# A hybrid attention and matrix-memory block on 8 cores: the norm factor moves from the activations to the projections, and the start of the program is reordered

## The chip, the cores and the metric

The program runs on the 8 cores of one Trainium2 chip. Every core has its own engines (TensorE for matmuls, VectorE, ScalarE, GpSimd, and SyncE, which issues the DMAs), its SBUF and its PSUM, and they share the HBM. In the profile's words PE is TensorE, PEld its weight loads, DVE is VectorE, ACT is ScalarE, POOL is GpSimd and SP is SyncE. All cores get the same program with different data and do not talk to each other. The metric is the device time of the slowest core in microseconds.

## What is computed

The reference, cut to what matters:

```python
u = rmsnorm(x) * pre_norm_w                     # x: (2048, 1024)
proj = u @ w_in                                 # 4616 columns
sb_q, sb_k, sb_v, sb_z, ml_q, ml_k, ml_v, ml_o, ml_z, ml_i, ml_f = split(proj)
# group A: stick-breaking attention, 8 heads of 64, strictly causal
y_sb = head_rmsnorm(stick_breaking(sb_q, sb_k, sb_v)) * silu(sb_z)
# group B: mLSTM, 4 heads of 128, after a causal convolution of 4 taps
ml_q, ml_k = split(silu(causal_conv(concat(ml_q, ml_k))))
y_ml = head_rmsnorm(sigmoid(ml_o) * mlstm(ml_q, ml_k, ml_v, ml_i, ml_f)) * silu(ml_z)
h = x + rmsnorm(concat(y_sb, y_ml) @ w_out)
out = h + sigmoid(h @ ple_w_gate + b) * (p @ ple_w_up)
```

The norm is `x * rsqrt(mean(x*x) + eps)`, one factor for each token (called rstd here), times one weight for each of the 1024 channels (pre_w). Everything is float32.

## The kernel before

Each core owns 256 of the 2048 tokens (16 runs of 16) as queries and computes keys and values of all tokens for itself. The tokens come in 8 groups of 256. The float32 products are made of three matmuls each: every operand is split into a rounded high part and the low rest (`w_hi`, `w_lo`, `u_hi`, `u_lo`), and a projection job sums high by low, low by high and high by high over 8 blocks of 128 channels, 24 matmuls in all. 128x256 of weights is a "w tile"; each is loaded in two halves, its high part is made by ACT (L836), its low part half by DVE, half by POOL (L440), in four pieces of two channel blocks. Four slots hold weight tiles, so tile n is loaded when the last job on tile n - 4 is done.

The program is a sequence of slots t, with one projection job in each, and every engine's program is written out slot by slot. Slots 0 to 3 make the attention queries (`sbq`, tiles 0 and 1), slots 4 to 7 the mLSTM queries (`mlq`, tiles 2 and 3), with 64 more columns for the tokens that the convolution needs. Then, from `T_ML` = 8, come 8 mLSTM groups of 8 slots: two jobs of values and gates (`mlv`, tile 4), four of keys (`mlk`, one for each head, tiles 5 and 6), two more of values (tile 7). From `T_SB` = 72 come 8 attention groups of 8 slots: `sbv` twice over two slots each, then `sbk` four times. From slot 136 come the gate projections and the tail: output projection, residual, embedding.

What belongs to a group follows its jobs at fixed distances. A key job of slot t is copied out of PSUM in slot t + 1 (`evacuate`), convolved there (`first_tap` on ACT L908, three taps on DVE L1177), goes through silu a slot later, and is split (L1192 on DVE, L1573 on POOL). The gates' running sums and maxima are a chain of small steps over PE and DVE (`gate_step`). `ML_SCORE` = 9 slots after its group's first the scores of a unit start on PE (L647), weighted by DVE (`ml_weigh`, L1289 to L1300); `ML_AV` = 11 after it their product with the values (`ml_values`, L665), which DVE adds to the state in `ml_sum` (L1314). The product uses two PSUM banks, so the next unit's product waits until `ml_sum` has read them.

The norm is applied to the activations, before the split. Rows of x are loaded (L469), squared and summed by ACT (`square_rows`, L813), turned into rstd by POOL, spread over all partitions by PE transposes (`statistics`, L617) and copied to `rstd_bc` by DVE (L1103). With them DVE scales the transposed activations, `stage`, in place (`prep_scale`, L1112), ACT makes the high part (`prep_high`, L821), POOL the low one (`prep_low`, L1564). So `statistics`, `prep_scale`, `prep_high`, `prep_low` lie in a chain ahead of every group's first job. At the program's start two rows of x and the constants are loaded first, then the own activations (`stage`, 128x2560), then the weights.

Two PSUM banks (`proj`) serve all projection jobs in turn: job j waits until job j - 2 has been read out.

## Time and profile before

| | us |
|---|---|
| median of 3 runs | 761.93 (759.38 to 777.54) |
| profiled execution, slowest core's span | 757.2 |
| spans of the 8 cores in it | 749.8 to 757.2 |
| PE busy | 675.7 (89%) |
| DVE busy | 575.7 (76%) |
| ACT busy | 385.2 (51%) |
| POOL busy | 343.5 (45%) |
| DMA | 62.86 MB, mean 83 GB/s |

A busy share is time in which at least one instruction of the engine runs; matmuls are pipelined and overlap, so PE at 89% is not PE at its peak. In a row of the trace, the text in square brackets is the idle time ahead of the instruction and what ended it.

### The profile page before, as it was taken

To read this page: it belongs to the slowest core of one execution; us is meant where nothing else is said; L and a number is where in the kernel's file an instruction comes from. 1 tells how busy PE (TensorE), PEld (TensorE's weight loads), DVE (VectorE), ACT (ScalarE), POOL (GpSimd) and SP (SyncE) were. 2 spreads that over 40 slices of the span, in tenths; PEclk is the share of its full clock that TensorE was granted. 3 is DMA by queue.
4 is the path that set the end of the run, shared out by engine and by line. 5 is a ranking of instruction groups with operands and counts; after the bars stand their busy time and mean duration, and the time that the engine had idled before them with its cause. 6 is when DMAs were issued, how large, how long until landed. Compare 5 with 4: busy or idle time off the path is not lost.

```text
span 757.2 us, 17452 instructions; the slowest of 8 cores (749.8 to 757.2 us)
## 1 busy us (share of the span) xinstructions
PE 675.7 (89%) x4947; PEld 641.2 (85%) x4947; DVE 575.7 (76%) x1446; ACT 385.2 (51%) x885; POOL 343.5 (45%) x367
## 2 busy tenths in 40 slices
PE   0577699999898989897899999999999999998997
PEld 0476689899898989896698888898999989998997
DVE  2757768787978797879868989897776757757774
ACT  3766665353535354445435545554544536566561
POOL 1535542222222132325425768676665637755650
PEclk9989899999999999998989999999999999999999
DMA  8985620101010110133210100110101015643911
GB/s 240 280 259 149 220 85 2 57 1 58 1 57 2 57 30 30 56 108 109 65 56 1 31 28 23 35 53 6 57 1 58 4 55 170 192 128 115 321 66 57
DMA packets 48556, 62.86 MB, mean 83 GB/s; under 512 B 2896, under 2 KB 44112, under 8 KB 47824
## 3 DMA queue, kind: packets, MB, share of 16 engines
q1 hardware_dynamic: 48464, 61.75, 26.2%
q8 instruction: 44, 0.72, 0.4%
q14 instruction: 48, 0.39, 0.2%
HBM read 60.70 MB, written 1.05 MB: 82 GB/s over the span
## 4 chain that ended last, share of the span: by engine, by line
PE 52%; DVE 24%; issue 12%; ACT 4%; DMA 3%; SPq 3%; DVEq 1%; POOL 1%; ACTq 0%; POOLq 0%
PE proj L607 39%; DVE stage L1112 5%; DVE conv_out L1177 4%; PE bank L680 3%; DVE acc L1314 3%; DMA w_in<-w_tiles 2%; DVE pml L1300 2%; PE bank L708 2%; DMA stage<-x_groups 2%; PE bank L665 2%; DVE w_lo L440 1%; SPq L486 1%; PE bank L729 1%; DVE pml L1293 1%; PE bank L696 1%
## 5 line engine op out<-in xcount | busy, mean ns | idle before, releaser
L607 PE MATMUL proj<-w_hi,u_lo 128*128 128x256 f32 (+2 forms) x592 | 193.6, 327 | 2.3 <-DVE u_lo L1496 1.2
L607 PE MATMUL proj<-w_lo,u_hi 128*128 128x256 f32 (+2 forms) x592 | 186.2, 315 | 0.0
L607 PE MATMUL proj<-w_hi,u_hi 128*128 128x256 f32 (+2 forms) x592 | 186.2, 315 | 0.0
L607 PE MATMUL proj<-u_hi,w_lo 128*128 128x256 f32 x512 | 151.5, 296 | 4.5 <-DVE vml L1158 4.5
L1564 POOL TENSOR_TENSOR u_lo<-stage,u_hi 128x512 fp32r<-128x512 f32 x68 | 88.4, 1300 | 137.8 <-ACT u_hi L821 137.8
L607 PE MATMUL proj<-u_lo,w_hi 128*128 128x256 f32 x512 | 146.6, 286 | 0.0
L607 PE MATMUL proj<-u_hi,w_hi 128*128 128x256 f32 x512 | 146.4, 286 | 0.0
L607 PEld LDWEIGHTS proj<-w_hi,u_lo 128*128 128x128 f32 x592 | 117.7, 199 | 9.4 <-issue 4.5
L607 PEld LDWEIGHTS proj<-w_hi,u_hi 128*128 128x128 f32 x592 | 116.9, 197 | 5.7
L607 PEld LDWEIGHTS proj<-w_lo,u_hi 128*128 128x128 f32 x592 | 117.2, 198 | 4.5
L607 PEld LDWEIGHTS proj<-u_hi,w_lo 128*128 128x128 f32 x512 | 99.8, 195 | 5.1 <-issue 5.0
L607 PEld LDWEIGHTS proj<-u_lo,w_hi 128*128 128x128 f32 x512 | 99.7, 195 | 0.0
L607 PEld LDWEIGHTS proj<-u_hi,w_hi 128*128 128x128 f32 x512 | 99.4, 194 | 0.0
L440 POOL TENSOR_TENSOR w_lo<-w_in,w_hi 128x512 fp32r<-128x512 f32 (+1 forms) x46 | 65.2, 1438 | 55.0 <-ACT w_hi L836 55.0
L1112 DVE SCALAR_TENSOR_TENSOR stage<-stage,vec,rstd_bc 128x256 f32<-128x256 f32 (+1 forms) x144 | 85.0, 634 | 4.9 <-DMA stage<-x_groups 4.0
L1600 POOL TENSOR_TENSOR a_parts<-lb,a_parts 128x480 fp32r<-128x480 f32 (+7 forms) x64 | 54.0, 844 | 68.4 <-DVE a_parts L1359 68.4
L1177 DVE SCALAR_TENSOR_TENSOR conv_out<-conv_in,vec,conv_out 128x256 f32<-128x256 f32 x108 | 65.7, 608 | 9.7 <-ACT conv_out L908 1.4
L821 ACT CAST u_hi<-stage 128x512 fp32r<-128x512 f32 x68 | 41.7, 613 | 42.3 <-DVE stage L1112 42.1
L1593 POOL TENSOR_TENSOR sp_lo<-sp_f,sp_hi 128x480 fp32r<-128x480 f32 (+7 forms) x64 | 56.7, 886 | 7.1 <-DVE sp_hi L1340 7.1
L954 ACT ACTIVATE sp_f<-bank 128x480 f32<-128x480 f32 (+7 forms) x64 | 25.5, 399 | 61.9 <-PE bank L682 52.8
L836 ACT CAST w_hi<-w_in 128x512 fp32r<-128x512 f32 (+1 forms) x92 | 50.5, 619 | 11.6 <-DMA w_in<-w_tiles 11.6
L665 PE MATMUL bank<-vml,pml 128*128 128x130 f32 x288 | 39.0, 282 | 19.1 <-DVE acc L1314 18.7
(200 smaller groups left out, 1450.1 us busy)
## 6 DMA issues: line engine op xcount, KB each, us to landing
w_in<-w_tiles SPq DMA_DIRECT2D x46, 512.0 KB, 6.1
stage<-x_groups SPq DMA_DIRECT2D x16, 1024.0 KB, 6.0
x_in<-x_rows SPq DMA_DIRECT2D x16, 512.0 KB, 7.2
gate_raw<-w_tiles SPq DMA_DIRECT2D x4, 1024.0 KB, 18.0
x_in<-x_own_rows SPq DMA_DIRECT2D x3, 512.0 KB, 7.1
stage<-x_own_t SPq DMA_DIRECT2D x1, 1280.0 KB, 11.0
stage<-x_own_only SPq DMA_DIRECT2D x1, 1024.0 KB, 5.7
x_res<-x_own_rows SPq DMA_DIRECT2D x1, 1024.0 KB, 12.5
```

What stands on the lines that cost most here:

```text
L440: return engine.tensor_tensor(low, raw, high.bitcast(F32), ALU.subtract)
L607: mm = pe.matmul(o, stationary(a, k), moving(b, k), start=(k == 0 and i == 0), stop=(k == depth - 1 and i == 2))
L665: mm = pe.matmul(ml_av[i][:, tile, :], pml[:, kb % 2, h, a, tile * P:(tile + 1) * P], vml[g % 2][:, b, c, h, :], start=first, stop=(m == 2 ...
L680: pe.matmul(z_ps[n % 2][:, i, js], ksb[:, 2 * p + i, b * P:(b + 1) * P], q[:, 2 * p + i, js], start=(i == 0 and m == 0), stop=False, skip_ ...
L821: nc.scalar.copy(prep_target(n, 0)[:, ks, :], stage[:, ks, 0:prep_width(n)]).then_inc(S["u_hi_done"], 1)
L836: nc.scalar.copy(high, raw).then_inc(S["w_hi_done"], 1)
L954: nc.scalar.activation(sp_f[s][:, :, js], z_ps[n % 2][:, :, js], ACT.Exp).then_inc(S["e_done"], 1)
L1112: op = nc.vector.scalar_tensor_tensor(out=stage[:, k, 0:width], in0=stage[:, k, 0:width], scalar=pre_w[:, k:k + 1], in1=prep_rstd(n), op0= ...
L1177: op = nc.vector.scalar_tensor_tensor(out=dst, in0=src, scalar=conv_w[:, chunk, j:j + 1], in1=dst, op0=ALU.mult, op1=ALU.add)
L1564: nc.gpsimd.tensor_tensor(prep_target(n, 1)[:, ks, :], stage[:, ks, 0:prep_width(n)], prep_target(n, 0)[:, ks, :].bitcast(F32), ALU.subtra ...
L1593: nc.gpsimd.tensor_tensor(sp_lo[s][:, :, js], sp_f[s][:, :, js], sp_hi[s][:, :, js].bitcast(F32), ALU.subtract)\
L1600: nc.gpsimd.tensor_tensor(a_lo[s][:, :, js], lb[n % RING_LB][:, :, js], a_hi[s][:, :, js].bitcast(F32), ALU.subtract)\
```

## The change

1. **Where the norm is applied.** `prep_scale` is gone. The activations of the 8 mLSTM and 8 attention groups are split as they come. The channel weights pre_w go into weight tiles 4 to 11 as they are split (`pre_weighted`): ACT multiplies while it makes the high part, one instruction for each channel block in place of one for two; a piece whose low part POOL makes also needs the raw tile scaled (another ACT instruction for each block), a piece of DVE's is one `scalar_tensor_tensor` for each block. The own tokens (tiles 0 to 3 and 12 to 17) have pre_w applied to the activations by ACT and DVE instead. The token's rstd is applied as a projection leaves PSUM: in the `evacuate` of the values as a scale for each partition, on keys and mLSTM queries as a product with `rstd_bc` on DVE.
2. **Who reads PSUM.** `mlq`, `mlk` and `sbk` jobs are now read out by DVE. An `sbk` job is scaled into `k_tmp` first, ACT makes the high part of that, and DVE the low part at the end of the slot (`sb_keys_low`); a new semaphore, `sbk_done`, holds the scores. The copy of the convolution's last three columns goes from ACT to DVE.
3. **The attention queries** stay in four PSUM banks of their own (`bank` 0 to 3, through `job_bank`) until slots 10 to 13, where they are scaled, split into high and low and (slot 20, four DMAs) doubled onto the other 64 partitions.
4. **The start.** SP loads the own activations and tile 0 in alternating halves, then tile 1, one constant block, the own rows, tiles 2 and 3, the first group's activations. Engines have the first 8 slots written out in this order. Jobs wait for weights and activations piece by piece. The rest of the constants comes at slot 5. The rows of x of group g are loaded and squared a group ahead (`ROWS_AT`, `RSTD_AT`), five rather than all 19 before the first unit's weights.
5. **One slot later**: convolution, silu, key split, gates, scores and products of the mLSTM groups (`ML_SCORE` 10, `ML_AV` 12). In PE's program the gate steps stand behind the slot's job, not ahead of it.
6. **Layouts**: weight tiles and the groups' activations (`stage_g`) lie without gaps, so that a load writes 4 or 8 KB in one run for each partition, before it was 1 KB.

The diff, cut:

```diff
-ML_SCORE, ML_AV, ML_ACC = 9, 11, 11
+ML_SCORE, ML_AV, ML_ACC = 10, 12, 12
...
-        add(p, "sbq", p=p, w=[p // 2])
+        add([(p // 2 * 2, 0, KT // 2), (p // 2 * 2 + 1, KT // 2, KT)], "sbq", p=p, w=[p // 2])
...
+W_LOAD_AT, W_SPLIT_AT = {n: -2 for n in range(W_SLOTS)}, {0: -2, 1: -2, 2: -2, 3: -2, 4: -2, 5: -2, 6: -2, 7: -2}
...
+EARLY_PIECES = {8: [(5, 0), (5, 1)], 9: [(5, 2), (5, 3)], 10: [(6, 0), (6, 1)], 11: [(6, 2), (6, 3)], 12: [(7, 0), (7, 1)],
+                13: [(7, 2), (7, 3)]}
+
+
+LOW_ON_DVE = {0: (0, 1, 2), 1: (0, 1), 2: (0, 1, 2, 3), 3: (0, 1), 4: (0, 1, 2, 3)}
...
+def pre_weighted(n):
+
+    return W_MLV <= n < W_ZO
...
+PREP_AT = {0: -2, 1: -2, 2: 10}
+for _n in range(3, len(PREPS)):
+    PREP_AT[_n] = T_ML + 8 * (_n - 2) + (2 if _n <= GROUPS else 1)
...
+RSTD_AT = [4, 4, 8, 12] + [T_ML + 8 * (g - 1) + 1 for g in range(2, GROUPS)]
+ROWS_AT = {T_ML + 8 * (g - 1) - 4: g for g in range(2, GROUPS)}
+ROW_BUFS, EARLY_ROWS = 5, 5
...
+        if pre_weighted(n) and on_dve(n, piece):
+            for k in range(2 * piece, 2 * piece + 2):
+                raw, high, low = w_parts(n, k)
+                op = engine.scalar_tensor_tensor(out=low, in0=raw, scalar=pre_w[:, k:k + 1], in1=high.bitcast(F32),
+                                                 op0=ALU.mult, op1=ALU.subtract)
+            return op
...
+        stage_at = {9: [2]}
+        for n in range(3, len(PREPS)):
+            stage_at.setdefault(PREP_AT[n - 1] + PREP_PIECES, []).append(n)
...
+        sp.dma_start(vec[:], vectors).then_inc(S["vec_loaded"], 16)
+        load_own(0)
+        load_raw(0, [0])
+        load_own(1)
+        load_raw(0, [1])
+        load_raw(1)
+        sp.dma_start(cst[:, 0:P], consts[:, 0:P]).then_inc(S["ident_loaded"], 16)
...
+            if t == 4:
+                load_rows(3)
+                load_rows(4)
...
+            if t == 9:
+                load_rows(5)
+                load_rows(6)
+            if t == T_ML + 12:
+                double_queries()
...
+                    for w in job["w"]:
+                        if FIRST_USE[w] == j:
+                            weight_piece_split(pe, w, k // 2)
...
+            if PREPS[n][0] in ("own_halo", "own"):
+                for k in range(2 * piece, 2 * piece + 2):
+                    op = nc.scalar.activation(prep_target(n, 0)[:, k, :], prep_source(n)[:, k, :], ACT.Copy, scale=pre_w[:, k:k + 1])
+            else:
+                ks = slice(2 * piece, 2 * piece + 2)
+                op = nc.scalar.copy(prep_target(n, 0)[:, ks, :], stage_g[:, ks, :])
...
+                if pre_weighted(n):
+                    for k in range(2 * piece, 2 * piece + 2):
+                        raw, high, low = w_parts(n, k)
+                        op = nc.scalar.activation(high, raw, ACT.Copy, scale=pre_w[:, k:k + 1])
+                        if not on_dve(n, piece):
+                            op = nc.scalar.activation(raw, raw, ACT.Copy, scale=pre_w[:, k:k + 1])
+                else:
+                    raw, high, low = w_parts(n, slice(2 * piece, 2 * piece + 2))
+                    op = nc.scalar.copy(high, raw)
...
+        first_tap(0, JOBS[mlq_jobs[0]])
+        first_tap(1, JOBS[mlq_jobs[1]])
+        conv_silu(0, 0)
         for piece in range(PREP_PIECES):
-            prep_high(0, piece)
-        act.wait_ge(S["vec_loaded"], 32)
-        for t in range(-1, T_END):
+            prep_high(1, piece)
+        w_high(4)
+        first_tap(2, JOBS[mlq_jobs[2]])
+        conv_silu(1, 1)
+        square_rows(3)
+        square_rows(4)
...
-        def prep_scale(n, piece):
-
-            kind, g = PREPS[n]
-            dve.wait_ge(S["stage_loaded"], 16 * (n + 1))
-            dve.wait_ge(S["stat_read"], g + 3 if kind == "ml" else 2)
-            width = prep_width(n)
-            for k in range(2 * piece, 2 * piece + 2):
-                op = nc.vector.scalar_tensor_tensor(out=stage[:, k, 0:width], in0=stage[:, k, 0:width], scalar=pre_w[:, k:k + 1],
-                                                    in1=prep_rstd(n), op0=ALU.mult, op1=ALU.mult)
...
+            elif kind == "mlk":
+                g, h = job["g"], job["h"]
+                dve.wait_ge(S["stat_read"], g + 3)
+                own_tally.wait(halo_kept[h])
+                op = nc.vector.tensor_tensor(conv_in[:, h, HALO:HALO + GT], o[:, 0:GT], rstd_bc[:, g * GT:(g + 1) * GT], ALU.mult)
...
+                op = nc.vector.scalar_tensor_tensor(out=vml[g % 2][:, t, 1, hs, 0:ML_DIM], in0=o[:, 0:WC].rearrange("p (h d) -> p h d", h=2),
+                                                    scalar=rstd_col[:, col], in1=vml[g % 2][:, t, 0, hs, 0:ML_DIM].bitcast(F32),
+                                                    op0=ALU.mult, op1=ALU.subtract)
...
+                g, p = job["g"], job["p"]
+                op = nc.vector.tensor_tensor(k_tmp[:, p % 2, :], o[:, 0:GT], rstd_bc[:, g * GT:(g + 1) * GT], ALU.mult)
...
+        def queries_scaled(p):
+            dve.wait_ge(S["job_done"], p + 1)
+            dve.wait_ge(S["squares_done"], 3)
+            nc.vector.scalar_tensor_tensor(out=q_tmp[:, p, :], in0=bank[p][:, 0:OWN], scalar=SB_SCALE, in1=rstd_bc[:, SEQ:SEQ + OWN],
+                                           op0=ALU.mult, op1=ALU.mult).then_inc(S["q_scaled"], 1)
...
+        def sb_keys_low(j):
+            p = JOBS[j]["p"]
+            dve.wait_ge(S["high_done"], JOBS[j]["high"])
+            low, high = slice(SB_DIM, P), slice(0, SB_DIM)
+            for h in (2 * p, 2 * p + 1):
+                op = nc.vector.tensor_tensor(ksb[low, h, :], k_tmp[high, p % 2, :], ksb[high, h, :].bitcast(F32), ALU.subtract)
+                low, high = high, low
+            op.then_inc(S["sbk_done"], 1)
...
+            if ci < ML_HEADS:
+                halo = nc.vector.tensor_scalar(conv_in[:, h, 1:HALO], C["ident"][:, 0:HALO - 1], 0.0, None, ALU.mult)
+            else:
+                halo = nc.vector.tensor_copy(conv_in[:, h, 1:HALO], conv_in[:, h, GT + 1:GT + HALO])
+            halo_kept[h] = own_tally.done(halo)
...
+            for j in EVAC_AT.get(t, []):
+                evacuate(j)
+            if t == T_ML:
```

Three places in the engines' programs. The first is ACT in the first mLSTM group, where weight tiles 6 and 7 are split. Before:

```order
L868 CAST vml<-proj 128x2x128
L836 CAST w_hi<-w_in 128x2x256 x4
L813 ACTIVATE x_in,mean_sq<-x_in 128x1024
L821 CAST u_hi<-stage 128x512
L859 ACTIVATE conv_in<-cst 128x3
L864 COPY conv_in<-proj 128x256
L908 ACTIVATE conv_out<-conv_in,vec 128x256
```

ACT in the same group in the changed kernel, from the second half of tile 6 (rows of slots 10 and 11):

```order
L909 ACTIVATE x_in,mean_sq<-x_in 128x1024 [waits rows_loaded1]
L924 CAST u_hi<-stage_g 128x512 [waits stage_loaded]
L942 ACTIVATE w_hi<-w_in,vec 128x256 [waits raw_loaded2_1]
L944 ACTIVATE w_in<-w_in,vec 128x256
L942 ACTIVATE w_hi<-w_in,vec 128x256
L944 ACTIVATE w_in<-w_in,vec 128x256
L942 ACTIVATE w_hi<-w_in,vec 128x256 [waits raw_loaded2_1]
L944 ACTIVATE w_in<-w_in,vec 128x256
```

A tile that took four instructions takes twelve, and the wait for the second group's activations (`stage_loaded`) stands ahead of the second half of tile 6. The second place is DVE in the middle of an mLSTM group. Before:

```order
L1177 SCALAR_TENSOR_TENSOR conv_out<-conv_in,vec,conv_out 128x256 x3
L1112 SCALAR_TENSOR_TENSOR stage<-stage,vec,rstd_bc 128x256 x2
L1314 SCALAR_TENSOR_TENSOR acc<-acc,scal,bank 128x130 x4
L1197 SCALAR_TENSOR_TENSOR gate_sp<-gate_sp,gate_nf 128x8
L1289 TENSOR_TENSOR p_diag<-bank,exps 128x32
```

The same place of the changed kernel, a slot later in the group:

```order
L1341 SCALAR_TENSOR_TENSOR conv_out<-conv_in,vec,conv_out 128x256 x3
L1348 COPY conv_in<-conv_in 128x3
L1285 TENSOR_TENSOR conv_in<-proj,rstd_bc 128x256
L1485 SCALAR_TENSOR_TENSOR acc<-acc,scal,bank 128x130 x4
L1460 TENSOR_TENSOR p_diag<-bank,exps 128x32
```

Ahead of `ml_sum` (the acc row) two scalings of `stage` have gone and one read-out of a key job has come. The third place is DVE in an attention group, one slot with a key job to read out. Before:

```order
L1166 TENSOR_TENSOR ksb<-proj,ksb 64x256
L1167 TENSOR_TENSOR ksb<-proj,ksb 64x256
L1350 TENSOR_TENSOR lb<-lb,bank 128x2x192
L1336 SCALAR_TENSOR_TENSOR sp_f<-sp_f,bank 128x2x192
L1340 CAST sp_hi<-sp_f 128x2x192
L1342 TENSOR_TENSOR lb<-bank,sp_f 128x2x192
L1359 CAST a_parts<-lb 128x2x192
```

In the changed kernel:

```order
L1309 TENSOR_TENSOR k_tmp<-proj,rstd_bc 128x256
L1521 TENSOR_TENSOR lb<-lb,bank 128x2x192
L1507 SCALAR_TENSOR_TENSOR sp_f<-sp_f,bank 128x2x192
L1511 CAST sp_hi<-sp_f 128x2x192
L1513 TENSOR_TENSOR lb<-bank,sp_f 128x2x192
L1530 CAST a_parts<-lb 128x2x192
L1333 TENSOR_TENSOR ksb<-k_tmp,ksb 64x256 x2
```

The bank is freed by the slot's first instruction, and the low halves of the keys come at the slot's end, where they stood at its start.

## Rows read from the trace of the kernel before

**Rows 1.** Cores: span and mean granted TensorE clock.
```profile
core 7: 757.2 us, clock 0.962
```
**Rows 2.** Busy time by stretch of the program (columns in its first line).
```profile
core 7: us, PE busy (x) PEld busy (x) DVE busy (x) ACT busy (x) POOL busy (x), PEclk, DMA share, GB/s
0.00:24.30 24.30, 1.10 (x3) 0.47 (x3) 7.12 (x13) 11.26 (x22) 6.09 (x15) 1.00 0.88 247
24.30:48.00 23.70, 16.37 (x98) 15.61 (x99) 14.74 (x22) 14.65 (x31) 9.95 (x8) 0.86 0.95 284
48.00:71.60 23.60, 17.53 (x102) 16.15 (x101) 18.80 (x27) 15.97 (x34) 14.38 (x16) 0.92 0.53 160
71.60:107.60 36.00, 28.57 (x207) 27.35 (x208) 26.31 (x60) 26.80 (x59) 18.07 (x19) 0.91 0.59 189
107.60:356.00 248.40, 229.40 (x1796) 223.09 (x1794) 204.24 (x660) 113.18 (x264) 63.88 (x71) 0.95 0.12 38
356.00:403.00 47.00, 42.03 (x260) 37.83 (x260) 36.40 (x89) 18.73 (x39) 18.78 (x18) 0.93 0.24 77
403.00:642.90 239.90, 236.38 (x1657) 218.63 (x1656) 193.62 (x438) 121.78 (x293) 155.44 (x165) 1.00 0.13 41
```
**Rows 3.** PE's waits: us in total, times, longest us.
```profile
PE bank L665 <- DVE acc L1314: 18.7, 14, 4.0
PE bank L617 <- POOL rstd_col L1559: 17.6, 6, 11.6
PE proj L607 <- DVE w_lo L440: 10.6, 1, 10.6
```
**Rows 4.** PE in order of time, first group: start us, us, instruction.
```profile
71.62 0.36 PE L607 MATMUL proj<-w_hi,u_lo 128*128 128x264 f32 x1
...
80.46 0.35 PE L607 MATMUL proj<-u_hi,w_lo 128*128 128x256 f32 x1 [0.85 <-DVE vml L1158]
...
83.26 0.28 PE L607 MATMUL proj<-u_hi,w_hi 128*128 128x256 f32 x1
87.15 0.55 PE L607 MATMUL proj<-u_hi,w_lo 128*128 128x256 f32 x1 [3.62 <-DVE vml L1158]
87.50 0.41 PE L607 MATMUL proj<-u_lo,w_hi 128*128 128x256 f32 x1
```
**Rows 5.** PE in order of time: first matmul of the second group.
```profile
107.29 0.49 PE L607 MATMUL proj<-w_hi,u_lo 128*128 128x264 f32 x1
```
**Rows 6.** Instructions by line and shape, span: count, busy us, mean ns, idle before.
```profile
L836 ACT CAST w_hi<-w_in 128x512 fp32r<-128x512 f32 x88 | 48.3, 619 | 11.6 <-DMA w_in<-w_tiles 11.6
L908 ACT ACTIVATE conv_out<-conv_in,vec 128x256 f32<-128x256 f32 x36 | 21.7, 603 | 5.1
L864 ACT COPY conv_in<-proj 128x256 f32<-128x256 f32 x32 | 11.9, 373 | 2.8
L440 POOL TENSOR_TENSOR w_lo<-w_in,w_hi 128x512 fp32r<-128x512 f32 x44 | 62.1, 1433 | 43.8 <-ACT w_hi L836 43.8
L1573 POOL TENSOR_TENSOR kml<-conv_out,kml 128x256 fp32r<-128x256 f32 x32 | 26.0, 814 | 66.0 <-DVE kml L1192 66.0
```
**Rows 7.** DVE by line and shape, 107.6 to 356 us.
```profile
L1112 DVE SCALAR_TENSOR_TENSOR stage<-stage,vec,rstd_bc 128x256 f32<-128x256 f32 x56 | 24.4, 477 | 0.0
```
**Rows 8.** DVE by line and shape, 403 to 642.9 us.
```profile
L1112 DVE SCALAR_TENSOR_TENSOR stage<-stage,vec,rstd_bc 128x256 f32<-128x256 f32 x56 | 40.8, 769 | 0.0
L1166 DVE TENSOR_TENSOR ksb<-proj,ksb 64x256 fp32r<-64x256 f32 x27 | 11.3, 418 | 15.3 <-ACT ksb L885 14.7
```
**Rows 9.** Two shorter stretches, columns as in rows 2.
```profile
12.00:16.00 4.00, 0.70 (x3) 0.18 (x1) 1.65 (x5) 0.18 (x2) 0.73 (x2) 1.00 0.90 211
718.00:720.00 2.00, 2.00 (x19) 2.00 (x18) 1.90 (x2) 1.30 (x5) 0.00 (x0) 1.00 1.02 418
```
**Rows 10.** ACT in order of time, first group: the gates' table load and exp.
```profile
88.25 1.28 ACT L918 ACT_TABLE_LOAD   x1
89.55 0.21 ACT L918 ACTIVATE gate_sp<-gate_nf 128x8 f32<-128x8 f32 x1
```

569 lines of the change are left out of this document (331 added, 238 removed).

## The prediction

> **What bounds the kernel now.** I read the cores first: the slowest spans 757.2 us at a clock of 0.962 [rows 1]. Then the busy times by stretch [rows 2], cut where the stages change: the first mLSTM group begins at 71.62 us, the second at 107.29; both are read off the only job kind with 264 columns [rows 4, 5]. The reader is to see four different kernels in one. From 0 to 48 us the DMA engines are 88% and 95% busy and PE works 17.5 of 48 us. From 48 to 107.6 PE works 46 of 59.6 us. In the mLSTM groups 1 to 7 (107.6 to 356) PE works 229.4 of 248.4 us and DVE 204.2. In the attention groups from 403 on PE works 236.4 of 239.9. Last the waits of PE [rows 3]: statistics 17.6 us and the first weights 10.6, all at the start; and 18.7 us in 14 waits of the values' product for `ml_sum`. So the start is bound by arrivals and by chains, the mLSTM groups by PE with DVE close behind, the attention groups by PE alone.
>
> The time to win is thus at the start. PE needs 24 matmuls a job; from the first at 80.46 to the last at 83.26 they step at 0.12 us [rows 4], 2.9 us in all: eight jobs (four a fifth wider) are some 25 us, and the first group's eight another 23. They take 107.3.
>
> **Part 1, the start and the first group.** No step before the first projection needs a statistic any more; what remains is loads, splits and matmuls. I follow the two things that can end last.
>
> The loads. Ahead of the first group's jobs SP issues the own activations 1.31 MB, tiles 0 to 3 4.19, a constant block 0.07, own rows 1.31, the first group's activations 1.05, tile 4 with its gate columns 1.08: 9.0 MB. Ahead of the second group's activations come also tile 5 (1.05), two rows (1.05), constants (0.27), tiles 6 and 7 (2.10), two rows (1.05), then those activations (1.05): 15.6 MB. Rates in this trace: 284 GB/s in the stretch of the start that is all transfer [rows 2], 418 in the tail, where rows are 8 KB long [rows 9]. The longer runs of the new layout speak for more than 284, eight cores loading at once for little more; I take 300. Transfer starts late by 3.2 us (at 284, the 6.0 MB of the first 24.3 us take 21.1), and the table of gate columns, 32 bytes a run, costs about 1 us (the rate falls to 211 while it passes [rows 9]). Tile 4 is then in at 3.2 + 30 + 1 = 34 us, the second group's activations at 3.2 + 52 + 1 = 56.2 us.
>
> The first eight jobs end at about 39: tile 3 is in at 3.2 + 6.9/0.3 = 26, and two tiles of wide jobs are 14 us of PE behind tile 2 (22.7), with one gap, and the clock low for part of it. So the first mLSTM job starts near 40 in place of 71.6.
>
> The ACT queue. A tile of four casts at 0.62 [rows 6] becomes twelve activations of 256 columns (tile 4, all on DVE: eight). No row shows this instruction. From below it costs what a 256-column copy out of PSUM does (L864), 0.37, from above what the first tap does, 0.60, which like it reads SBUF and scales by a column of `vec` [rows 6]. The first tap also adds a bias, so I take 0.45, and keep both ends. ACT now meets the wait for the second group's activations in slot 10, ahead of the second half of tile 6. Behind it stand, on ACT: the cast of those activations 0.6; tile 6's second half 8 x 0.45 = 3.6; the gates' table load, exp and a like log 1.7 [rows 10]; queries and another cast 1.4; tile 7's first half 1.8; a tap, queries, a cast 1.9; tile 7's second half 3.6. That is 14.6 us; then POOL's last low piece 1.4 [rows 6], the quarter job that waited for it 0.7 and the group's last job 2.9. 56.2 + 19.6 = 76 us is the start of the second group. It was 107.3: a gain of **31.3 us**. PE idles before slots 12 and 14 meanwhile, and its clock will be low after these gaps as it was at 87 us, where a matmul takes 0.41 in place of 0.28 after 3.6 us idle [rows 4]; I count that as hidden in the waits, and it costs some 2 us where it isn't.
>
> Ends of this term. Slow: 247 GB/s and 0.60 give 67.4 + 22.6 = 90, a gain of 17. Fast: at 418 the loads are early, and the ACT queue itself decides: from tile 4 at 25 some 44 activations at 0.37 and 12 us of other work, then 5.0, 59 in all, a gain of 48.
>
> Here a rule speaks against the change. The Trainium skill, "VectorE: DVE Perf Modes", section on the TRN2 errata, says that ScalarE pays a fixed cost for each instruction that reads SBUF, with 224 + columns cycles at 1.2 GHz. By it 512 columns take 0.61, and the trace agrees with 0.62; 256 take 0.40, so a POOL piece goes from 0.61 to 1.6 us. By its 0.40 in place of 0.45 the twenty activations of the sum would be 1 us shorter.
>
> **Part 2, mLSTM groups 1 to 7.** DVE loses 56 `prep_scale` instructions: 24.4 us here, 3.5 a group [rows 7]. It gains four read-outs of 256 columns at 0.42 (as L1166, which reads as many from PSUM [rows 8]), 1.7; the statistics' copy of as many columns, 0.4; and four copies of three columns, for which I put 0.1 each as an estimate. Net 1.0 us less of 29. In the slots ahead of `ml_sum` it is 0.9 less and 0.5 more. ACT loses four copies at 0.37 [rows 6] and the halos and gains two squares of a row, about nothing. So of the 18.7 us of waits I take back only 3: **-3 us**. From below, all of them, and the clock that they cost: -12. New here is PE's wait for statistics at the end of slot 1 of each group. POOL gets to them when DVE has made key split 2 in slot 0. PE's slack: it waited for `ml_sum` in slot 7, then has 4.4 us of slot 7 and 6 of slots 0 and 1, 10.4; DVE has some 2.6 slots of work to that point, at 204.2/56 = 3.6 each 9.5 [rows 2], and POOL 0.8 for the key split [rows 6] and, estimated, 1.1 for three small steps. So it could wait 1 us a group, up to 2 if DVE is late: **+7 to +14** at worst, none if DVE keeps up. I put it at nothing in the sum and keep it as a rival.
>
> **Part 3, attention groups and tail.** DVE loses 40.8 us of scaling for seven preparations [rows 8], 5.8 each, and gains four read-outs a group, 1.7; its 14.7 us of waits for ACT's key copy go [rows 8]. But PE had only 3.5 us idle in 240 [rows 2]. The first attention group (356 to 403) has 5. I take **-2 us** for both. The new wait: the first pair's score in slot 6 needs `sb_keys_low` from the end of DVE's slot 5, where it stood at its start. DVE's slot is 193.6/48 = 4.0 us of work against 5 of PE [rows 2]; where DVE is behind, PE waits up to 1 us, 8 in all. The last preparations move from POOL to DVE, hidden by PE's own 2.9 us jobs; uncovered they would cost 3.5. The weights' pieces of tiles 8 to 11 take 3 us more of ACT each; ACT is busy 18.7 of 47 us there [rows 2], so nothing. Part 3 ends: -6 to +8.
>
> **Sum.** 757.2 - 31.3 - 3 - 2 = 720.9 in the profile's own time. The median of the runs is 4.7 above the profiled span, so 725.6; I say **725**.
>
> **Rivals.**
> - *The loads run faster.* The runs of 4 to 8 KB speak for it (418 [rows 9]); that 284 was seen with 95% busy engines speaks against it. At 400 tile 4 is in at 27, and ACT's queue ends the group at about 62: 757.2 - 45 - 5 + 4.7 = 712. The Trainium skill, "DMA: Bandwidth & Descriptors", "Where 436 GB/s comes from", puts a core's share of HBM at about 358 GB/s; by that the second group starts at 68 and the time is 717. The 418 of the tail lies above it. Chance of this case 0.23.
> - *The waits move into the groups.* Statistics 2 us in seven groups, 14, and no 3 us gained: 742. For it: 10.4 against 11.4 above. Against it: DVE's slots are shorter than before. Chance 0.20, a sixth of it above 746.7.
> - *The start hardly shortens.* If the groups' work behind the start is late by as much as PE is early (ACT and DVE each have some 30 us of work in the first group's eight slots), half the gain is lost: 745 to 757. Chance 0.05.
> - *Slower.* All 64 key jobs are freed by DVE now, 32 of which ACT freed. From the point where DVE lags more than one slot (4.5 us) behind PE, every key job waits for its bank. 52 us more than forecast, 0.8 for each, make it 777. DVE is busy 204 of 248 us before and less after, which speaks against it. Chance 0.04.
> - My forecast 0.48, with 716 to 736 as its own range.
>
> **How the numbers follow.** The bounds of the first term (17 to 48) alone span 708 to 739. The fast rival is inside down to 708, the waiting one up to 742; what is left out is 2 in 10. About 2%, 15 us (746.7 to 777.2), is what a measurement of this kernel tells from no change. Faster by more: 0.48 + 0.23 + 0.17 = 0.88. Within: 0.03 + 0.05 = 0.08. Slower 0.04.
>
> **What would show it.** The first 264-column job near 40 us and the second group's near 76; PE waiting in slots 12 and 14 for w_lo (POOL), ACT waiting for the DMA of `stage_g` at about 56; `w_hi` activations at 0.37 to 0.60; groups 1 to 7 with 34.5 to 35.5 us each, and a wait of `bank<-rstd_col` in them of less than 1 us. Groups from 403 on unchanged at 40. It is wrong if a group from the second on is longer than before, or if the first job is not before 50.

## Result and the profile after

The changed kernel takes 773.36 us, median of 4 runs (770.35 to 792.41), beside 760.65 (758.72 to 777.54) for the kernel before on the same chip: a ratio of 1.018, 95% interval 1.015 to 1.021. It is slower by almost 2%, where 725 and a gain of 5% were forecast. (Executions in which one die ran longer than the other at a lower clock count in no ratio here; without them the medians are 759.4 for the kernel before, 772.8 for the changed one, 758.8 for e1 and 751.0 for e6 below, and of e7, which had two of them, the two others are given.) Here is where the loss lies: first the slowest core and core 7, the one of [rows 1], then the busy time by stretch, with columns as in [rows 2], cut within 0.4 us of these events: first 264-column job, second group's, first attention job, first job of the tail.

```profile
core 6: 772.4 us, clock 0.947
core 7: 762.7 us, clock 0.957
```

```profile
core 6: us, PE busy (x) PEld busy (x) DVE busy (x) ACT busy (x) POOL busy (x), PEclk, DMA share, GB/s
24.30:44.50 20.20, 16.91 (x117) 16.24 (x115) 14.57 (x25) 13.13 (x28) 9.67 (x9) 1.00 0.97 300
44.50:85.50 41.00, 31.13 (x199) 30.01 (x199) 30.54 (x78) 32.85 (x74) 17.27 (x21) 0.79 0.43 139
85.50:344.60 259.10, 238.08 (x1831) 233.02 (x1831) 201.63 (x681) 117.61 (x257) 72.76 (x90) 0.93 0.22 68
344.60:651.50 306.90, 283.18 (x1887) 259.17 (x1886) 223.99 (x499) 145.11 (x345) 168.55 (x174) 0.97 0.12 38
651.50:772.40 120.90, 107.94 (x839) 105.15 (x838) 78.15 (x149) 66.03 (x152) 58.70 (x59) 0.96 0.43 138
```

The mLSTM groups 1 to 7 and the attention groups of the kernel before, cut at its own events:

```profile
107.30:361.20 253.90, 233.15 (x1822) 226.49 (x1820) 209.03 (x670) 115.57 (x271) 67.04 (x74) 0.95 0.14 43
361.20:642.70 281.50, 274.77 (x1888) 253.12 (x1887) 225.08 (x516) 138.06 (x325) 170.86 (x179) 0.99 0.13 42
```

The reader is to see four things. The start did most of what it was to do: the first job with 264 columns, at 71.6 before, now comes at 44.6. The first mLSTM group gave 5 us of it back, 41.2 for 35.7. The seven groups behind it are together 5 us longer. And the attention groups are 25 us longer, the tail 6, where the two together were forecast at 2 us less. DVE, which was to lose 4 us of work in each attention group, is as busy there as before: 224.0 and 225.1 us.

The waits of PE over the whole span (us, times, longest), the answer to [rows 3]:

```profile
PE bank L746 <- DVE pml L1471: 19.8, 9, 3.0
PE bank L699 <- DVE w_lo L507: 12.4, 1, 12.4
PE bank L808 <- DVE lb L1521: 10.5, 9, 1.5
PE bank L780 <- DVE ksb L1333: 9.5, 6, 2.9
PE bank L722 <- DVE rstd_bc L1240: 6.9, 1, 6.9
```

The 18.7 us for `ml_sum` are gone (0.2 is left), and of the 17.6 us for statistics 7.6 are left, now for DVE's read-out of them (`rstd_bc`: the row of 6.9 and one of 0.7). In their place PE waits for `ml_weigh` (L1471), for the key lows (L1333) and for the logarithms' weights (L1521), all DVE's. Over the attention groups the longest waits of ACT and DVE have changed sides. In the kernel before ACT's key copy waited for PE, and DVE waited little for ACT's `sp_f` (an exponential and a logarithm of the scores):

```profile
ACT ksb L884 <- PE proj L607: 27.2, 23, 3.7
DVE sp_f L1336 <- ACT sp_f L956: 14.9, 14, 1.7
```

In the changed kernel the copy waits for DVE, and DVE's own wait for `sp_f` has more than tripled:

```profile
DVE sp_f L1507 <- ACT sp_f L1063: 52.5, 41, 2.1
ACT ksb L982 <- DVE k_tmp L1309: 94.6, 30, 6.1
```

One key slot, ACT first, then DVE, then PE:

```profile
422.38 0.41 ACT L982 CAST ksb<-k_tmp 64x256 fp32r<-64x256 f32 x1 [4.33 <-DVE k_tmp L1309]
422.80 0.41 ACT L983 CAST ksb<-k_tmp 64x256 fp32r<-64x256 f32 x1
423.23 0.52 ACT L1061 ACTIVATE sp_f<-bank 128x416 f32<-128x416 f32 x1
423.84 0.55 ACT L1063 ACTIVATE sp_f<-sp_f 128x416 f32<-128x416 f32 x1
```

```profile
419.96 1.82 DVE L1333 TENSOR_TENSOR ksb<-k_tmp,ksb 64x256 fp32r<-64x256 f32 x2
421.81 0.42 DVE L1309 TENSOR_TENSOR k_tmp<-proj,rstd_bc 128x256 f32<-128x256 f32 x1
422.15 0.65 DVE L1521 TENSOR_TENSOR lb<-lb,bank 128x480 f32<-128x480 f32 x1
422.72 0.69 DVE L1541 COPY oacc<-bank 128x512 f32<-128x512 f32 x1
424.49 0.59 DVE L1507 SCALAR_TENSOR_TENSOR sp_f<-sp_f,bank 128x416 f32<-128x416 f32 x1 [1.09 <-ACT sp_f L1063]
```

```profile
422.06 0.34 PE L780 MATMUL bank<-q_lo,ksb 128*128 128x208 f32 x1 [2.77 <-DVE ksb L1333]
```

ACT stands 4.33 us idle at the copy of the key highs until DVE begins its slot, and only behind these copies come the exponential and logarithm that DVE needs in the same slot: DVE waits 1.09 us for them. This closes a loop: DVE's `k_tmp`, ACT's copies, ACT's `sp_f`, DVE's `sp_f`, DVE's lows, the next `k_tmp`. DVE writes `k_tmp` at 414.81 and again at 421.81, 7.0 us later; the two lows of this turn took 1.82 us, and PE waited 2.77 us for them, the first pair's.

### The profile page after: what moved, and what is told of

It is laid out like the page before. It is cut to its first block, busy times and chain, and to the rows that moved or that the text cites. A ratio compares the mean times of both kernels' runs of the same rounds, so it can differ in the third digit from the quotient of the medians.

```text
span 772.4 us, 17176 instructions; the slowest of 8 cores (760.8 to 772.4 us)
## 1 busy us (share of the span) xinstructions
PE 689.1 (89%) x4947; PEld 655.5 (85%) x4947; DVE 556.9 (72%) x1441; ACT 386.9 (50%) x873; POOL 332.9 (43%) x368
## 4 chain that ended last, share of the span: by engine, by line
PE 54%; DVE 23%; issue 12%; ACT 8%; POOL 1%; DVEq 1%; DMA 1%; ACTq 0%; SPq 0%; POOLq 0%
PE proj L699 37%; PE bank L763 4%; DVE ksb L1333 3%; PE bank L780 3%; DVE conv_out L1341 2%; PE bank L699 2%; PE bank L808 2%; PE bank L746 2%; DVE scal L1439 1%; DVE w_lo L503 1%; DVE sp_f L1507 1%; ACT sp_f L1063 1%; ACT sp_f L1061 1%; DVE scal L1441 1%; PE bank L829 1%
## 5 line engine op out<-in xcount | busy, mean ns | idle before, releaser
L1757 POOL TENSOR_TENSOR u_lo<-stage_g,u_hi 128x512 fp32r<-128x512 f32 x64 | 84.0, 1316 | 104.0 <-ACT u_hi L924 103.7
L699 PEld LDWEIGHTS proj<-u_hi,w_lo 128*128 128x128 f32 x512 | 105.5, 206 | 3.1 <-issue 3.1
L699 PEld LDWEIGHTS proj<-u_lo,w_hi 128*128 128x128 f32 x512 | 105.0, 205 | 0.0
L699 PEld LDWEIGHTS proj<-u_hi,w_hi 128*128 128x128 f32 x512 | 104.5, 204 | 0.0
L507 POOL TENSOR_TENSOR w_lo<-w_in,w_hi 128x512 fp32r<-128x512 f32 x41 | 58.3, 1435 | 59.0 <-ACT w_in L944 31.6
L1507 DVE SCALAR_TENSOR_TENSOR sp_f<-sp_f,bank 128x480 f32<-128x480 f32 (+7 forms) x64 | 27.9, 436 | 57.3 <-ACT sp_f L1063 57.2
L982 ACT CAST ksb<-k_tmp 64x256 fp32r<-64x256 f32 x32 | 13.0, 406 | 102.5 <-DVE k_tmp L1309 97.3
L1771 POOL TENSOR_TENSOR kml<-conv_out,kml 128x256 fp32r<-128x256 f32 x32 | 25.1, 786 | 85.1 <-DVE kml L1361 85.1
L1333 DVE TENSOR_TENSOR ksb<-k_tmp,ksb 64x256 fp32r<-64x256 f32 x64 | 46.1, 721 | 1.4
L746 PE MATMUL bank<-mq_hi,kml 128*128 128x256 f32 (+15 forms) x128 | 28.3, 284 | 20.6 <-DVE pml L1471 19.8
```

Source lines behind the costliest of these rows:

```text
L507: return engine.tensor_tensor(low, raw, high.bitcast(F32), ALU.subtract)
L699: mm = pe.matmul(o, stationary(a, k), moving(b, k), start=(k == 0 and i == 0), stop=(k == depth - 1 and i == 2))
L746: mm = pe.matmul(ml_sc[n % 2][:, i, js], kml[g % 2][:, h, a, b * P:(b + 1) * P], (mq_hi, mq_lo)[c][:, h, js], start=(i == 0 and m == 0), s ...
L1333: op = nc.vector.tensor_tensor(ksb[low, h, :], k_tmp[high, p % 2, :], ksb[high, h, :].bitcast(F32), ALU.subtract)
L1507: nc.vector.scalar_tensor_tensor(out=sp_f[s][:, :, js], in0=sp_f[s][:, :, js], scalar=LN_MAX, in1=z_ps[n % 2][:, :, js], op0=ALU.min, op1= ...
L1757: nc.gpsimd.tensor_tensor(prep_target(n, 1)[:, ks, :], stage_g[:, ks, :], prep_target(n, 0)[:, ks, :].bitcast(F32), ALU.subtract).then_inc ...
```

## Experiments

Times are medians in us, ratios are to the kernel before on the same chip (its median there is 756.6 to 759.0). The stage lengths are of each profiled execution's slowest core, from the first matmul of a kind in the trace: `start` is the time to the first 264-column job, `g0` the first mLSTM group, `g1-7` the other seven. The same code took up to 5 us more or less in `g1-7` (e4 254.3, e10 249.1) and up to 4 at the start, so smaller differences of these stages between two kernels say little; in the attention groups the same code agreed within 2 us, in the tail within 3 (that of e11 excepted, see there). Where no other kernel is named, an edit is against the changed kernel.

```
kernel                  start  g0    g1-7   attn   tail   time    ratio (95%)
before                  71.6   35.7  254.0  281.5  114.5  760.65  1
changed                 44.6   41.2  259.1  306.9  120.5  773.36  1.018 (1.015-1.021)
e1_keys_late            44.0   41.2  259.1  293.6  122.7  760.01  1.003 (1.001-1.005)
e2_sb_prep_scaled       45.0   41.3  260.2  280.5  115.2  743.56  0.982 (0.980-0.985)
e3_sbk_psum_noscale     43.5   41.2  259.5  280.4  115.0  741.6   0.980 (0.977-0.983)
e4_scales_behind        44.9   41.2  254.3  305.0  119.0  765.76  1.012 (1.009-1.015)
e5_scaled_scales        43.0   42.4  254.1  281.9  115.4  739.04  0.975 (0.971-0.978)
e6_first_pair_early     45.9   41.3  259.0  285.0  118.8  751.33  0.990 (0.986-0.994)
e7_stat_early           46.3   41.0  252.0  282.5  115.4  (738.7, 739.5)
e8_all_scaled           46.5   41.0  263.0  281.8  115.2  747.91  0.986 (0.983-0.989)
e9_low4_first           44.3   44.7  253.4  282.3  115.8  742.17  0.980 (0.978-0.982)
e10_order_only          46.5   41.9  249.1  285.2  121.6  748.63  0.989 (0.985-0.992)
e11_before_scales       71.2   35.4  258.2  280.8  118.3  764.37  1.009 (1.006-1.011)
e12_lows_ahead          46.8   41.7  251.2  285.2  115.1  741.01  0.977 (0.973-0.980)
e13_no_preweight        44.9   40.5  249.7  280.3  115.4  733.88  0.967 (0.964-0.971)
```

### The attention groups: e1, e2, e3, e6

e1, ACT's part of the edit (the two key copies move behind the exponentials of their slot):

```
-                evacuate(j)                  # in ACT's slot, first
+                if JOBS[j]["kind"] != "sbk":
+                    evacuate(j)
...
                 group_decay(n)
+            for j in EVAC_AT.get(t, []):
+                if JOBS[j]["kind"] == "sbk":
+                    evacuate(j)
```

> The changed kernel with one move: ACT's two copies of the key parts (ksb from k_tmp) stand behind the exponentials of the same slot, not ahead of them. Theory A (hand-over: in the attention groups ACT now stands at these copies until DVE's k_tmp comes, 94.6 us in 30 waits, its softplus behind them comes late, and DVE then waits 52.5 us for sp_f): the attention groups lose most of the 25 us that they gained over the kernel before; DVE's wait for sp_f falls from 52 to under 25 us, whole time 773 - 15..20 = 753 to 758. Theory B (DVE's work itself: low parts read from two SBUF tensors at 721 ns beside POOL): DVE does the same work, 770 to 776. Theory C (PE waits for the key lows at the end of the slot, 9.5 us): later copies make this worse, 775 to 785.

e2, its core (attention activations scaled ahead by DVE; keys out of PSUM by ACT and DVE as in the kernel before):

```
+            nc.vector.tensor_tensor(stage_g[:, ks, :], stage_g[:, ks, :],
+                                    rstd_bc[:, g * GT:(g + 1) * GT].unsqueeze(1).broadcast_to([P, 2, GT]), ALU.mult)\
+                .then_inc(S["sb_scaled"], 1)
...
-                nc.scalar.copy(ksb[0:SB_DIM, 2 * p, :], k_tmp[0:SB_DIM, p % 2, :])
+                nc.scalar.copy(ksb[0:SB_DIM, 2 * p, :], o[0:SB_DIM, 0:GT])
```

> The changed kernel with the attention groups done as before: their activations are multiplied by the norm factor on DVE ahead of the jobs, and keys and values are read out of PSUM without it, key highs by ACT and key lows by DVE straight from PSUM. Start and mLSTM groups stay those of the changed kernel. Theory A and C (read-out of the keys through k_tmp is what the attention groups lose by): the attention groups return from 307 to about 282 us and the whole time is 773 - 25 = 748, faster than the kernel before too. Theory B (DVE's total work): DVE gets 5.8 us a group of scaling for 3.7 a group of copies and slower lows, no gain, 770 to 776. If the attention stage is slower for another reason (the stage before ends with a lower clock, tiles, addresses), it stays at 307.

e3 (the same read-out of the keys without any scaling of them; of the computation, their norm factor is left out):

```
-                op = nc.vector.tensor_tensor(k_tmp[:, p % 2, :], o[:, 0:GT], rstd_bc[:, g * GT:(g + 1) * GT], ALU.mult)
+                nc.vector.tensor_tensor(ksb[SB_DIM:, 2 * p, :], o[0:SB_DIM, 0:GT], ksb[0:SB_DIM, 2 * p, :].bitcast(F32), ALU.subtract)
```

> The changed kernel, with the norm factor of the attention keys left out of the computation: neither the activations nor the keys are multiplied by it, and the keys are read out of PSUM as before (ACT highs, DVE lows). It has the read-out of e2 without its scaling. Theory A or C: 748 or a little less, as e2. Theory B: below e2 by the scaling of 5.8 us a group on DVE, so e3 - e2 near -15 or more. If e2 and e3 agree within 3 us, DVE's amount of work in this stage has no price.

e6, against e1 (DVE's side; ACT's copies of this pair go back to the head of the slot):

```
+            for j in EVAC_AT.get(t, []):
+                if JOBS[j]["kind"] == "sbk" and JOBS[j]["p"] == 0:
+                    sb_keys_low(j)
             n = sb_unit_at(t, SB_ADD)
             if n is not None:
                 add_values(n)
```

> e1 with one more move: of the first pair of keys in each attention group, whose score comes in the very next slot, ACT's copies stay at the slot's start and DVE makes the lows ahead of add_values, not at the end of the slot. In e1 PE still waits 8.0 us for these lows (once a group, up to 3.1) and its busy time is 5.6 us above e2's for the same products, by lower clock behind the waits. Theory C (this one wait holds the rest): the attention groups go from 293.5 to about 280 and the time from 760.0 to 746 to 749, with the keys still read through k_tmp. Theory B (DVE's work, 225 us against 214 in e2): 757 to 760.

Measured: e1 took 13.3 us off the attention groups, half of their loss. ACT's wait for `k_tmp` fell from 94.6 to 6.1 us, DVE's for `sp_f` from 52.5 to 33.9:

```profile
DVE sp_f L1511 <- ACT sp_f L1063: 33.9, 38, 1.8
PE bank L780 <- DVE ksb L1337: 8.0, 5, 3.1
ACT ksb L982 <- DVE k_tmp L1313: 6.1, 1, 6.1
```

So A is right in kind and was too bold in size (DVE's wait was expected under 25 us, and the time at 753 to 758). C's time, 775 to 785, did not come, but the wait that it names stayed, the second of these rows: at most one a group for the first pair's lows, 8.0 us in all, and the clock behind it (PE is 4.7 us busier than in e2 for the same products, 279.8 and 275.1). e6 moved those lows and took another 8.6 us off, with the keys still read through `k_tmp`: 285.0, and 751.3 in all, nearer to the 746 to 749 that its text gives for C than to B's 757 to 760. e2 gives 280.5, the length of before, and the tail of before too, and the whole is 1.8% faster than the kernel before. e3 leaves out the scaling work that e2 has (20 us of DVE in this stage) and is only 2 us faster, the groups equally long: these 20 us of DVE's work have no price in this stage. Theory B is out as far as it speaks of the amount of DVE's work; what counts is who stands behind whom. Its other half, lows read from two SBUF tensors and stretched beside POOL, is not refuted by this: in the changed kernel such lows lie in the loop, and how much of the 25 us is their stretch was not measured. The last 3 to 5 us between the kernels that read through `k_tmp` (285.0 to 285.2 in e6, e10 and e12) and those that scale ahead (280.3 to 282.5) stay unexplained.

### The tail: e10, e12

e10 is the edit of e6 and that of e4 (next section) together:

> The changed kernel with nothing of it undone, only the order put right: e6 (ACT's key copies behind the exponentials, the first pair's lows early) and e4 (gate_scales behind ml_weigh) together. If these gains add: e6's 751.3 less 7.6 is 744, against a kernel before at 758.8. It tells how much of the way from 773 to e5's 739 is order alone, and how much is where the attention keys are scaled (about 5 us then). If e4's edit gives nothing here, 751.

It took 748.6 in place of 744. The mLSTM groups are the shortest of all, 249.1, but the tail is 121.6. Its first jobs step by 6.3, 7.3 and 6.1 us, where e5's step by 4.0. DVE, POOL and PE there:

```profile
630.97 2.81 DVE L1337 TENSOR_TENSOR ksb<-k_tmp,ksb 64x256 fp32r<-64x256 f32 x2
633.80 0.22 DVE L1525 TENSOR_TENSOR lb<-lb,bank 128x64 f32<-128x64 f32 x1
```

```profile
630.72 2.77 POOL L507 TENSOR_TENSOR w_lo<-w_in,w_hi 128x512 fp32r<-128x512 f32 x2 [1.04 <-ACT w_hi L947]
```

```profile
634.17 0.37 PE L808 MATMUL bank<-sp_hi,tri_r 128*128 128x64 f32 x1 [2.08 <-DVE lb L1525]
```

The two low parts take 0.42 us each alone. Here they take 2.81 us together and end about when POOL's weight split ends, and PE waits 2.08 us for what stands behind them on DVE. e12, against e10, moves them ahead of the splits, in DVE's order only:

```
+            for j in EVAC_AT.get(t, []):
+                if JOBS[j]["kind"] == "sbk" and JOBS[j]["p"] > 0:
+                    sb_keys_low(j)
             for n, at in W_SPLIT_AT.items():
                 if at == t:
                     w_low_dve(n)
```

> e10 with one move that touches only the last attention group: DVE makes the low parts of the last key pairs ahead of its share of the weight splits of that slot, not behind it. In e10 these pairs of 64x256 instructions, which read two SBUF tensors, take 2.81 us beside POOL's weight splits (2.77 us each) in the slots at 624, 631 and the jobs there step by 6.3, 7.3 and 6.1 us in place of 4.0 as in e5. Theory M (POOL beside them stretches the lows, and PE waits): ahead of POOL's splits they take about 0.84 a pair, the tail is 4 to 6 us shorter, 743 to 745. Theory N (the slots are long since the read-out of zo waits for the last lows, or by the amount of work): within 1.5 us of e10's 748.6.

The same lows in e12:

```profile
623.83 1.02 DVE L1337 TENSOR_TENSOR ksb<-k_tmp,ksb 64x256 fp32r<-64x256 f32 x2
629.13 0.85 DVE L1337 TENSOR_TENSOR ksb<-k_tmp,ksb 64x256 fp32r<-64x256 f32 x2
```

The jobs step by 4.2, 4.1 and 4.0 us again, the tail is 6.5 us shorter, the time 741.0, a little more than M's 4 to 6 us and 743 to 745. Theory M holds for the cause, and N is out. The move also does a second thing that M did not count: the lows now stand where DVE waited idle for ACT's `w_hi`, 0.6 to 1.1 us a slot in e10, and the two shares, some 2 us and up to 1 us a slot, were not told apart. With this e12 is the changed kernel with nothing undone and only four moves in the order of ACT's and DVE's queues: 0.977 of the kernel before, where the change as made is at 1.018.

### The mLSTM groups: e4, e5, e8, e11

e4, on DVE:

```
-            if 0 <= g < GROUPS and i == 4:
-                gate_scales(g)
...
                 ml_weigh(n)
+            if 0 <= g < GROUPS and i == 4:
+                gate_scales(g)
```

> The changed kernel, with one move in the mLSTM groups: DVE's gate_scales, some ten instructions of four columns, stands behind the ml_weigh of the same slot and not ahead of it. In the trace PE waits once a group up to 3.0 us for that ml_weigh, 15.8 us in seven groups, and runs at 1.2 GHz for some 4 us behind it. Theory D (gate_scales in front makes this wait): the waits fall to under 4 us, the mLSTM groups are 10 to 18 us shorter, 755 to 763 in all. Theory E (the wait comes of the whole chain being one slot later, DVE is behind by more than gate_scales): moves 0 to 4 us, the wait reappears at ml_sum or at the next score.

In the changed kernel the place reads so (DVE, POOL, then PE):

```profile
209.32 1.65 DVE L1439 TENSOR_SCALAR scal<-exps,cst 128x4 f32<-128x4 f32 x1
211.08 1.19 DVE L1441 SCALAR_TENSOR_TENSOR scal<-run_col,cst,scal 128x4 f32<-128x4 f32 x1
214.07 0.63 DVE L1471 SCALAR_TENSOR_TENSOR pml<-bank,exps,pml 128x144 fp32r<-128x144 f32 x2
```

```profile
209.41 1.29 POOL L1757 TENSOR_TENSOR u_lo<-stage_g,u_hi 128x512 fp32r<-128x512 f32 x1 [2.27 <-ACT u_hi L924]
210.96 1.28 POOL L1757 TENSOR_TENSOR u_lo<-stage_g,u_hi 128x512 fp32r<-128x512 f32 x1
```

```profile
214.85 0.30 PE L746 MATMUL bank<-mq_hi,kml 128*128 128x144 f32 x1 [2.61 <-DVE pml L1471]
217.90 0.52 PE L699 MATMUL proj<-u_hi,w_lo 128*128 128x256 f32 x1
218.22 0.41 PE L699 MATMUL proj<-u_lo,w_hi 128*128 128x256 f32 x1
```

The first two rows are of `gate_scales`. They work on four columns and take 1.65 and 1.19 us while POOL makes `u_lo`; the same two lines a little later, at 212.58 and 212.97, take 0.28 and 0.22. This stretch is 2.3 us of the 2.61 for which PE waits, and it reaches PE because `gate_scales` stands in front. In each of the seven groups one or two of these instructions are stretched so, by 1.1 to 2.3 us; at 358.7, where POOL does nothing, none is, and PE waits 1.06 us. No run moved POOL's `u_lo` and left `gate_scales` in its place, so the shares of the two in the stall are read from these rows and not from an experiment. After the wait a matmul of 256 columns takes 0.41 in place of 0.28 until 222.5 (granted clock 0.50 from 217.9 to 222.5, the lower of its two levels): the stall costs more than its length. In the stretch, e4's largest waits are

```profile
PE proj L699 <- DVE conv_in L1285: 9.9, 7, 1.7
PE bank L726 <- DVE a_col L1375: 4.2, 4, 1.3
PE bank L763 <- DVE acc L1485: 2.6, 1, 2.6
```

The wait for `pml`, 15.8 us in seven, is gone from them, but not PE's idle time: it is 21.2 us in e4's stretch and 21.1 in the changed kernel's, between the same events. The long waits came back as shorter ones, of which the largest sum is for the bank that DVE's read-out of the keys frees. What the stage lost, 4.8 us, is PE's busy time, 233.2 for 238.0, at a mean clock of 0.95 for 0.93. D holds for the wait and not for the time: the measured gain is 0.65%, some 5 us, not 10 to 18; E's 0 to 4 us is nearer, and as it said the waits reappeared. The gain itself is sure: with `gate_scales` ahead groups 1 to 7 take 259.0 to 260.2 us in five kernels (changed, e1, e2, e3, e6), with it behind 249.1 to 254.3 in seven (e4, e5, e7, e9, e10, e12, e13).

e5 has the diffs of e2 and e4 both.

> The two edits of e2 (attention groups scaled ahead) and e4 (gate_scales behind ml_weigh) together. If the two losses are independent, their gains add: e2 took 743.6, e4 took 7.6 off the changed kernel (on a chip where the kernel before takes 756.6), so 736. If e4's edit only moved DVE's lateness on into the next stage (its attention groups were 2 us shorter than the changed kernel's, though), then 740 to 744.

The ratios of e2 and e4 multiply to 0.976 (0.982 x 1.012 / 1.018), and 0.975 was measured: they add.

e11 is e4's diff on the kernel before.

> The kernel before, with e4's edit alone: gate_scales behind ml_weigh. In the kernel before PE waits for ml_sum (18.7 us in 14 waits), not for ml_weigh. Theory D' (only the changed kernel, one slot later in scores and conv, has the stall that this edit mends): within 2 us of the kernel before. Theory L (gate_scales stands in the way in both): 4 to 8 us less than the kernel before, and then e4's gain says nothing of the change.

The kernel before gets slower by 0.9% from it, where D' said no more than 2 us and L a gain. So the stall that e4 mends is the changed kernel's own. Of the difference 4.2 us lie in groups 1 to 7; the 3.8 of the tail do not come of the edit alone, as the slowest core's clock there was 0.87 in this execution, 0.96 in that of before. PE's wait for `ml_sum` is the same there (16.7 us for 17.0 in the groups); what is new are small waits for values' lows (3.1 us) and for the gates' steps (2.9 and 2.5 for 1.8 and 0.4). Why this order costs more in the one kernel was not tried further.

e8, against e7, the kernel of the next section with `gate_scales` behind (its core: the loop that scales takes the mLSTM groups from the third on, and ACT reads their keys out; not shown: their activations are also prepared one slot later):

```
-                    if PREPS[n][0] == "sb" and at + piece - 1 == t:
+                    if scaled_before(n) and at + piece - 1 == t:
                         prep_scale(n, piece)
...
+                own_tally.done(nc.scalar.copy(conv_in[:, h, 1:HALO], conv_in[:, h, GT + 1:GT + HALO]))
+                own_tally.wait()
+                nc.scalar.copy(conv_in[:, h, HALO:HALO + GT], o[:, 0:GT]).then_inc(S["freed_act"], 1)
```

> e7 with the mLSTM groups from the third on scaled ahead as well, their keys read out of PSUM by ACT and the halo kept by ACT, as in the kernel before; only their later slots stay. Theory H (read-out by DVE, on which ACT's first tap and PE's bank then wait, costs the mLSTM groups more than the scaling saves): 3 to 8 us less than e7. Theory I (DVE's work in the mLSTM groups is what counts, 3.5 us a group more here): 3 to 10 us more than e7. No difference within 2 us would mean that the two ways cost these groups the same.

e8 is 9 us slower than e7 (747.9 to 738.7 and 739.5), all of it in groups 1 to 7: 263.0 to 252.0. DVE has this row more there,

```profile
L1275 DVE TENSOR_TENSOR stage_g<-stage_g,rstd_bc 128x512 f32<-128x512 f32 x28 | 24.6, 879 | 0.0
```

and PE waits 11.3 us for `ml_sum` and 9.1 for a gate column (4.3 and 3.4 in e7). So the direction and size of I came, and applying the factor at the read-out is worth about 10 us in the mLSTM groups against scaling ahead in the new layout. I's reason, more work for DVE, is not shown: with its read-outs gone DVE is busy for 204.2 us there, 202.8 in e7. PE is busy 7.6 us longer, at a mean clock of 0.94 for 0.97, and idle 3.3 us longer. Whether it is DVE's order, ACT's read-out or the later slot was not separated. In the attention groups the factor at the read-out is worth nothing (e12 285.2, e5 281.9).

### The start and the first group: e7, e9, e13

e7, against e5, in DVE's loop:

```
-                if RSTD_AT[c] + 1 == t:
+                if RSTD_AT[c] + 1 == t and c != 3:
                     read_statistics(c)
...
+            if RSTD_AT[3] == t:
+                read_statistics(3)
             for j in EVAC_AT.get(t - 1, []):
                 if JOBS[j]["kind"] == "mlk":
                     conv_taps(conv_index(JOBS[j]), JOBS[j]["h"])
```

> e5 with one move in the first mLSTM group: DVE's read-out of the second group's statistics stands in slot 12, ahead of that slot's convolution taps, and not at the start of slot 13. In the changed kernel PE waits 6.9 us for it at the gate's first matmul, since the taps stand in front and take 3.37 us (1.65 without POOL beside them). Theory F (this wait is the reason why the first group took 41 us): the first group is 4 to 6 us shorter, 730 to 732. Theory G (something else is due at the same time: w_lo of tile 7 from POOL at 75, or the conv chain): 0 to 2 us, and PE waits at the next job instead.

The wait went from 7.0 us in e5 to 3.5 us, PE then waited up to 3.0 us for the keys' read-out in its place, and the group is 41.0 for 42.4. In time no difference: theory G.

e9, against e5, DVE's side (ACT's taps and Silu move back likewise):

```
         w_low_dve(3)
-        conv_taps(0, 0)
         evacuate(mlq_jobs[1])
-        conv_taps(1, 1)
         evacuate(mlq_jobs[2])
         w_low_dve(4)
+        conv_taps(0, 0)
+        conv_taps(1, 1)
         conv_taps(2, 2)
```

> e5 with another order at the start: DVE reads out the second and third mLSTM query job and makes the low parts of tile 4 ahead of the convolution taps of the first two heads, and ACT splits the first group's activations and tile 4 ahead of the taps and Silu that wait for DVE. In e5 the first 264-column job comes at 43.7 us, when DVE has made these low parts (40.3 to 45.2), and ACT stands 3.5 us idle ahead of tile 4. Theory J (the order of the two queues sets the first job): it starts at 39 to 41, and the second group starts 3 us earlier too, 736 in all. Theory K (DVE's amount of work up to the second group is what sets it: 14 + 31 us busy of 21 + 41): the first job starts at 39 to 41, but the first group becomes longer by as much and the time stays within 1.5 us of e5's 739.

The first job came at 44.3, not at 39 to 41, and the first group took 44.7. DVE now waited 2.96 us for the job whose read-out it had moved forward, and the low parts of tile 4 took 3.32 us in place of 4.97, without POOL beside them; kernels with the start of e5 have their first 264-column job anywhere between 43.0 and 46.8. Both theories missed the first job's time. J is out, and the ratio of 0.980 lies above e5's 0.975. PE now waits 5.0 us for POOL's `rstd_col` where it waited 0.6; that this comes of the work put off is likely and was not tried.

e13, against e5 (of the computation, the norm's channel weights are left out for tiles 5 to 11):

```
 def pre_weighted(n):

-    return W_MLV <= n < W_ZO
+    return n == W_MLV
```

> e5 with part of the computation left out: the norm's weights are not multiplied into the weight tiles 5 to 11 (only tile 4 keeps them), so that ACT has four casts of 512 columns a tile where it has twelve or eight activations of 256, and DVE a plain subtraction. It takes some 8 us of work off ACT in the first mLSTM group. Theory P (the prediction's: ACT's queue of weight splits ends the first group): the second group starts 5 to 8 us earlier, at 78 to 81 in place of 85.9, and the time falls by as much, 731 to 734. Theory Q (DVE's queue of taps, read-outs and queries, stretched beside POOL, sets it; DVE's work falls by 1 us): the first group is 0 to 3 us shorter, 736 to 739.

The first group is 1.9 us shorter than e5's, and its second group begins at 85.4, as in e5. With ACT's queue relieved the loads end it at two places,

```profile
56.93 1.06 ACT L909 ACTIVATE x_in<-x_in 128x1024 f32<-128x1024 f32 x1 [1.84 <-DMA x_in<-x_rows]
60.66 0.62 ACT L926 CAST u_hi<-stage_g 128x512 fp32r<-128x512 f32 x1 [1.32 <-DMA stage_g<-x_groups]
```

and PE still waits 4.7 us for DVE's read-out of statistics. The time is the one that P gave (733.9), the place is not: P wanted the second group at 78 to 81. The 5 us show in the groups behind (249.7 for 254.1) and in the attention groups (280.3 for 281.9); e10, with all its weights multiplied in, has 249.1 in the same groups, so this place is not sure. e7, e9 and e13 each took away one suspect, and none made the second group start earlier than e5's 85.4. Loads, ACT's queue and DVE's queue end within a few us of each other there; which of them holds the last 5 us wasn't separated further.

## Why the prediction was wrong

The forecast of 725 with 708 to 742 as its range misses the 773 by 48 us. The stages add up to this: the start and the first group gained 10 us less than forecast, groups 1 to 7 are off by 8, the attention groups and the tail by 33, and some 3 us go the other way (last item). The prediction's own sign of being wrong, a group from the second on longer than before, came. By its steps:

- **First 264-column job near 40.** 44.6. The rate of 300 GB/s was right (300 in the stretch from 24.3 on). Tile 4 did not wait for its load: its low parts came last in a DVE queue of read-outs and taps, behind PE's own jobs and with POOL beside them. An error of 4.6 us. The stretch beside POOL alone would not explain it: in e9 the low parts are not stretched, and the job still comes at 44.3.
- **ACT's queue, second group at 76.** 85.8. The instruction that no row showed took 0.50 us and stepped by 0.40, inside the bounds. But ACT did not meet the wait for the second group's activations (it got there at 59.46, they were in), and not `w_lo` from POOL ended the group: PE waited 6.9 us for the statistics' read-out, which stood behind three taps at 3.37 us on DVE, in place of 1.65 when POOL is quiet. The gain through the start was 21.5 us in place of 31.3, inside the 17 to 48 given.
- **Groups 1 to 7, -3 us.** +5.1. The statistics' wait that was the rival stayed under 1 us, as the sum had it. The wait for `ml_sum` went as far as 0.2 us, further than I took. The term failed by what was not asked: with scores one slot later the next wait is for `ml_weigh` behind `gate_scales`, one of up to 2.6 us a group in place of two of 1.3 on average, and behind the long one the clock is low; POOL's `u_lo` beside `gate_scales` is a large part of its length, 2.3 us of 2.61 in the slot shown. Mean clock 0.93 for 0.95, PE 4.9 us busier for the same products. DVE's work fell as forecast, by 7.4 us in seven groups (209.03 to 201.63, forecast 1.0 a group). The prediction's 248.4 us for these groups of before, and its 34.5 to 35.5 a group, also come of a cut at 356 us; the first attention job is at 361.2, and the groups took 254.0.
- **Attention groups and tail, -2 us, at worst +8.** +31.4. This is the step that failed. It counted DVE's work, which was wrong by its price (a low part from `k_tmp` took 708 ns on average where the 418 of rows 8 was left standing), so that DVE, forecast at 4 us less a group, stayed as busy as before; and e3 shows that an amount of work like this has no price here anyway. It did not ask what stands behind the moved hand-over: the part lists that "its 14.7 us of waits for ACT's key copy go", and they went, but the arrow was turned round. ACT, which had waited for PE at the copy, now waits for DVE, and DVE's `sp_f` needs ACT in the same slot. e1 prices this at 13.3 us. The new wait that it did name, the first pair's lows, was put at up to 1 us; it was up to 2.9, 9.5 in all, and e6 prices it at 8.6 with the clock. The tail had no term of its own for this; e12 prices the lows' place behind the weight splits, beside POOL's, at 6.5.
- **The rivals.** The slower rival (all key jobs freed by DVE, 0.8 us each, 777) gave nearly the time that came and not the mechanism: PE's wait for a bank that DVE frees is absent from the changed kernel's groups, and only e4 and the kernels built on it show it, at 9.4 to 10.0 us. That the time came near it was luck. The range was too narrow because the attention groups had been given bounds for a wait and none for a loop.
- **From the span to the time.** 4.7 us were added. In every execution on record the time is 1.5 to 1.9 us above the slowest core's span; 761.93 was the middle of three with 777.54 among them. The forecast was 3 us too high by this, against the direction of the other errors.

## What to carry to other kernels

When a read-out moves from one in-order engine to another, draw for one slot who waits for whom in both directions: a copy that stood harmlessly at the head of a queue because it waited for PE becomes the head of a loop when it waits for an engine that needs that queue's next results. A saving on an engine that isn't the bound can be worth nothing, as in e3, and an edit that shifts stages by a slot needs the neighbours' order gone over again: here four moves in two queues turned 1.018 into 0.977, and the same move of `gate_scales` gains in one kernel and loses in the other. Where one part of a change pays (the start, some 20 us here) and another doesn't (the keys' read-out in the attention groups), the parts can be had apart: e5, at 0.975, is the fastest complete kernel here, level with e12 within their intervals.

## What the runs showed of the hardware

DVE instructions that read two SBUF tensors were stretched while POOL worked beside them. The low parts of the queries, alike in both DVE rows; POOL works beside the first, at this row and at a weight split from 71.65 on, and does nothing from 74.6 to 78.7:

```profile
70.05 1.27 POOL L1757 TENSOR_TENSOR u_lo<-stage_g,u_hi 128x512 fp32r<-128x512 f32 x1 [2.16 <-ACT u_hi L924]
```

```profile
70.35 1.68 DVE L1324 TENSOR_TENSOR q_lo<-q_tmp,q_hi 64x256 fp32r<-64x256 f32 x2
77.15 0.84 DVE L1324 TENSOR_TENSOR q_lo<-q_tmp,q_hi 64x256 fp32r<-64x256 f32 x2
```

and over the attention groups the key lows, from `k_tmp` in the changed kernel, from PSUM in e2:

```profile
L1333 DVE TENSOR_TENSOR ksb<-k_tmp,ksb 64x256 fp32r<-64x256 f32 x60 | 42.5, 708 | 1.3
```

```profile
L1315 DVE TENSOR_TENSOR ksb<-proj,ksb 64x256 fp32r<-64x256 f32 x31 | 13.2, 427 | 0.4
L1314 DVE TENSOR_TENSOR ksb<-proj,ksb 64x256 fp32r<-64x256 f32 x31 | 13.0, 418 | 24.1 <-ACT ksb L980 23.8
```

The Trainium skill states this in "SBUF — State Buffer", "Who interferes with whom": a VectorE instruction with two SBUF inputs contends with a GpSimd instruction that reads SBUF, and one with a single SBUF input, outside the two-port modes, does not. These rows agree: with two SBUF inputs 708 ns on average, 418 where POOL is idle and up to 1.42 us beside it; with one of the two inputs from PSUM 418 to 427 ns, also where POOL works all the while; 2.81 us for a pair beside POOL's split in e10 and 0.85 in e12. Short instructions with one tensor input were hit too: a CAST of 128x64 (`sp_hi`) took 1.30 us at 622.23 in e12 beside POOL's split and 0.20 at 635.30 in e10, and the 128x4 TENSOR_SCALAR above 1.65 for 0.28; which mode of the engine they ran in no row shows. The prediction left the lows at the price of a row with a PSUM input and so left the rule out. By it the lows belong where POOL is idle; to keep the scaled keys in PSUM would be the other way, and was not tried.
